# Gating one-hot tiles on ScalarE in every third group of four tokens

## The edit

In every third group (g = 2, 5, 8, ...) VectorE makes `hot1` as a plain one-hot tile for four tokens in one comparison, in place of four instructions that compare and multiply. ScalarE then multiplies the four 128 x 128 tiles in place with their gate columns, and TensorE waits for that semaphore instead of VectorE's. ScalarE's gating of group g + 1 stands in its program ahead of the copy of group g. An unused semaphore, `y_zero`, is dropped.

```diff
+GATED_EACH = 3
@@ TensorE
-            pe.wait_ge(sm["hot_dve"], g + 1)
+            if g % GATED_EACH == GATED_EACH - 1:
+                pe.wait_ge(sm["hot_gated"], g // GATED_EACH + 1)
+            else:
+                pe.wait_ge(sm["hot_dve"], g + 1)
             for j in range(TOK4):
                 a = te.matmul(bank[:, j * P:(j + 1) * P], hot2[:, r, j, :], hot1[:, r, j, :], start=True, stop=True)
@@ ScalarE
+        def gate_hot(g):
+
+            if g < GROUPS4 and g % GATED_EACH == GATED_EACH - 1:
+                ac.wait_ge(sm["hot_dve"], g + 1)
+                for j in range(TOK4):
+                    t0 = g * TOK4 + j
+                    a = se.activation(hot1[:, g % HOT_SLOTS, j, :], hot1[:, g % HOT_SLOTS, j, :], ACT.Copy, scale=sel_t[:, 0, t0:t0 + 1])
+                a.then_inc(sm["hot_gated"], 1)
+
         for g in range(GROUPS4):
+            gate_hot(g + 1)
             stage_out(g)
@@ VectorE
-            for j in range(TOK4):
-                a = ve.tensor_scalar(hot1[:, r, j, :], iota128[:], sel_t[:, 1, t0 + j:t0 + j + 1], sel_t[:, 0, t0 + j:t0 + j + 1],
-                                     ALU.is_equal, ALU.mult)
+            if g % GATED_EACH == GATED_EACH - 1:
+                a = ve.tensor_tensor(hot1[:, r], iota128[:].unsqueeze(1).to_broadcast([P, TOK4, P]),
+                                     sel_t[:, 1, t0:t0 + TOK4].unsqueeze(2).to_broadcast([P, TOK4, P]), ALU.is_equal)
+            else:
+                for j in range(TOK4):
+                    a = ve.tensor_scalar(hot1[:, r, j, :], iota128[:], sel_t[:, 1, t0 + j:t0 + j + 1], sel_t[:, 0, t0 + j:t0 + j + 1],
+                                         ALU.is_equal, ALU.mult)
             a.then_inc(sm["hot_dve"], 1)
```

More of the change, by code:

```diff
@@ L128, in program @@
                "conv_inv pool_mm pool_scaled p_hi p_lo c_hi c_lo ln_y ln_sig ln_out gates merge_p merge_c merge_add m_hi m_lo x_mix")
-    semaphores("q_out h_mm h_tok scores route soft_e soft gated sel_mm sel_t gate_tok hot_dve hot_mm staged")
-    semaphores("gelu weighed act_hi act_lo row_used dot_gelu dot_weight y_zero y_act y_dve y_turn bias_mm bias_row x_peer gain_f")
+    semaphores("q_out h_mm h_tok scores route soft_e soft gated sel_mm sel_t gate_tok hot_dve hot_gated hot_mm staged")
+    semaphores("gelu weighed act_hi act_lo row_used dot_gelu dot_weight y_act y_dve y_turn bias_mm bias_row x_peer gain_f")
     semaphores("ffn_g ffn_silu ffn_u ffn_m f_hi f_lo x_ffn x_norm v_out qk_out lam lam_exp score_mm biased neg_max prob "
```

## The computation

```python
cand_idx = (i1[..., :, None] * N_KEYS + i2[..., None, :]).reshape(PEER_CHUNK, PEER_HEADS, -1)
top_s, pos = lax.top_k(cand, PEER_TOPK)
experts = jnp.take_along_axis(cand_idx, pos, axis=-1)
gate = jax.nn.softmax(top_s.astype(jnp.float32), axis=-1).astype(hc.dtype)
u = jnp.take(expert_u, experts, axis=0)
act = jax.nn.gelu(jnp.einsum('chkd,cd->chk', u, hc))
v = jnp.take(expert_v, experts, axis=0)
return jnp.einsum('chk,chkd->cd', gate * act, v)
```

## The kernel as it stood

| | before |
|---|---|
| median of three runs | 2637.68 us |
| the profiled execution: its own time, its span | 2644.83 us, 2643.0 us |
| TensorE matmul busy | 2552.2 us (97%) |
| VectorE busy | 1870.6 us (71%) |
| ScalarE busy | 976.0 us (37%) |
| GpSimd busy | 567.5 us (21%) |
| first and last matmul of the one-hot tiles (L525) | 608.8 and 795.8 us |

### Its profile

The page is one execution under the profiler, slowest core; times in us unless marked ns, Lnnn a source line. Parts: engine busy times, 40 slices in busy tenths (PEclk is TensorE's granted clock), DMA queues, the critical chain, the costliest instruction groups (busy, mean ns, idle before and its releaser), DMA issues. The chain is left out here.

```text
span 2643.0 us, 31827 instructions
## 1 busy us (share of the span) xinstructions
PE 2552.2 (97%) x12221; PEld 2151.6 (81%) x12221; DVE 1870.6 (71%) x3424; ACT 976.0 (37%) x1313; POOL 567.5 (21%) x431
## 2 busy tenths in 40 slices
PE   5999899999999999999999999999999988999997
PEld 3887699899999888888888887888887655788886
DVE  7997899798994888888888887554333757544423
ACT  3233333336773333333333335323223433323321
POOL 0000155551001444444433432000020202000000
PEclk8999999999999999999999999999999999999999
DMA  7522544746667999999999992222332311223221
GB/s 283 181 88 97 192 130 139 151 153 219 238 226 269 309 334 326 333 333 333 356 396 390 385 373 96 96 96 96 96 111 95 86 43 40 96 96 96 96 96 47
DMA packets 165879, 503.14 MB, mean 190 GB/s; under 512 B 17313, under 2 KB 60961, under 8 KB 163937
## 3 DMA queue, kind: packets, MB, share of 16 engines
q1 hardware_dynamic: 102320, 304.60, 34.0%
q0 software_dynamic: 39648, 140.30, 15.4%
q10 hardware_dynamic: 23760, 56.22, 5.8%
HBM read 458.15 MB, written 42.89 MB: 190 GB/s over the span
## 5 line engine op out<-in xcount | busy, mean ns | idle before, releaser
L347 PE MATMUL bank<-h_hi,w_hi 128*128 128x512 f32 (+1 forms) x2336 | 876.1, 375 | 23.8 <-DVE h_lo L1169 9.7
L349 PE MATMUL bank<-h_hi,w_lo 128*128 128x512 f32 (+1 forms) x2336 | 858.9, 368 | 0.0
L348 PE MATMUL bank<-h_lo,w_hi 128*128 128x512 f32 (+1 forms) x2336 | 858.6, 368 | 0.0
L1134 DVE TENSOR_TENSOR w_lo<-raw,w_hi 128x1024 fp32r<-128x1024 f32 x423 | 519.0, 1230 | 367.1 <-ACT w_hi L730 364.0
L730 ACT CAST w_hi<-raw 128x1024 fp32r<-128x1024 f32 x480 | 502.5, 1049 | 624.1 <-PE bank L349 567.9
L347 PEld LDWEIGHTS bank<-h_hi,w_hi 128*128 128x128 f32 x2336 | 442.6, 189 | 89.8 <-issue 21.6
L348 PEld LDWEIGHTS bank<-h_lo,w_hi 128*128 128x128 f32 x2336 | 442.3, 189 | 52.6 <-issue 1.0
L349 PEld LDWEIGHTS bank<-h_hi,w_lo 128*128 128x128 f32 x2336 | 441.4, 189 | 53.1
L347 PE MATMUL bank<-w_hi,act_hi 128*128 128x512 f32 x768 | 303.4, 395 | 3.1 <-DVE act_lo L1450 2.7
L349 PE MATMUL bank<-w_hi,act_lo 128*128 128x512 f32 x768 | 299.4, 390 | 0.0
L348 PE MATMUL bank<-w_lo,act_hi 128*128 128x512 f32 x768 | 299.3, 390 | 0.0
(11 more groups left out here) (242 smaller groups left out, 2752.9 us busy)
## 6 DMA issues: line engine op xcount, KB each, us to landing
raw<-expert_u_dram SPq DMA_DIRECT2D x128, 512.0 KB, 4.7
raw<-expert_v_dram SPq DMA_DIRECT2D x128, 512.0 KB, 9.1
raw<-ffn_gate_up_dram SPq DMA_DIRECT2D x88, 512.0 KB, 3.3
raw<-w_in_dram SPq DMA_DIRECT2D x52, 512.0 KB, 3.3
raw<-ada_w_dram SPq DMA_DIRECT2D x48, 512.0 KB, 5.1
g_scratch<-stage ACTq DMA_DIRECT2D x12, 2048.0 KB, 6.7
g_tile<-g_scratch SPq DMA_DIRECT2D x16, 1536.0 KB, 17.1
raw<-ffn_down_dram SPq DMA_DIRECT2D x44, 512.0 KB, 3.3
```

The lines of the kernel that those rows point to most:

```text
L347: te.matmul(out, a_hi, b_hi, start=start, stop=False)
L348: te.matmul(out, a_hi, b_lo, start=False, stop=False)
L349: te.matmul(out, a_lo, b_hi, start=False, stop=stop).then_inc(sm["blocks"], 1)
L1134: ve.tensor_tensor(w_lo[:, k % SPLIT_SLOTS, :], raw[:, i % RAW_SLOTS, :], w_hi[:, k % SPLIT_SLOTS, :].bitcast(F32), ALU.subtract).then_inc ...
```

## Forecast, written ahead of the run

TensorE was taken to bound the one-hot stage: VectorE's saving counted 0, waits for ScalarE's gating cost 24 us, cut to 20 us by earlier starts, taking 2638 us to 2658 us, range 2645 to 2670.

## On the chip

New time over old: 1.0087, so slower.

The changed kernel takes 2664.05 us (median of 4 runs, 2661.3 to 2666.59) against 2640.05 us for the kernel before (4 runs). The ratio is 1.0087, with a 95% interval of 1.0074 to 1.0101: slower by 24.0 us.

The account below looks back on a forecast made before the run.

Parts of the forecast that it names:

- VectorE's shorter group is worth nothing: One-hot stage, 609 to 796 us: TensorE sets about 1.95 us a group, so VectorE's saving counts as 0.
- The scaled 128x128 copies cost about 1.35 us for four: ScalarE in the one-hot stage: 128 added scaled copies at 0.33 us each, 1.35 us a gated group, 42 us in all.
- ScalarE overflows by 6 us even with perfect packing: One-hot stage: 42 us of added copies exceed ScalarE's only spare time, its 36.4 us of waiting for TensorE.
- Walking through ScalarE's program: One-hot stage, twelve groups with four gatings: ScalarE's lateness stalls TensorE about 3 us, eight times, 24 us.
- Some of it is regained: One-hot stage: copies started earlier win back part of the 24 us of TensorE stalls, leaving 20 us.
- Nothing later gives it back: Behind the one-hot stage: the 20 us loss stays in full, because TensorE is the bound there as well.

## Afterwards

### Why the prediction was right

The prediction was 2658 us (2645 to 2670), slower with 0.87; measured were 2664.05 us, 24.0 us over the kernel before. The main cause is that TensorE waits for the tiles that ScalarE multiplies with their gates (the gating), while ScalarE, in its program order, is still at the cast, the gelu and the DMA issue of the up-projection. Of the 25.1 us by which the stage grew, 14.5 us stand at the groups whose gating comes right behind these, and 5.2 us at those with one bank copy between. With one group in four gated right behind them the kernel takes 2698.14 us, with one in four gated two groups further on, the same work, 2643.87 us, and the kernel before 2641.63 us beside them. With all 128 scaled copies added to the old kernel but read by nobody it takes 2640.2 us.

- *VectorE's shorter group is worth nothing, because TensorE sets the pace and never waits.* Right. With the cheap comparison alone, and no gating anywhere, the time was 2640.23 us for 2639.42 (ratio 1.0002). VectorE had been busy 30.00 us of 30 in the stage, which looks like a bound; but TensorE was too, with no wait in front of its matmuls, and that is the row that decides.
- *The scaled 128x128 copies cost about 1.35 us for four.* Nearly right: 394 ns each, and four in a row 1.27 us. The Trainium skill, in "ScalarE: Activation LUTs", section "What ACT_TABLE_LOAD costs", gives 186 ns + 0.833 ns a column, 93 ns more for each pointer operand, and an overlap of 93 ns between neighbours. By these figures one scaled copy of 128 columns is an estimated 386 ns and four are about 1.27 us; the trace agrees with both.
- *ScalarE overflows by 6 us even with perfect packing, 42 us of copies for 36.4 us of waiting.* Wrong as a reason, and harmless only because it set no term of the sum. The same copies added where nobody waits for them cost nothing: ScalarE's wait for TensorE shrank to 7.6 us and did not run out. The copies' 40.9 us of recorded time raised ScalarE's busy time in the stage by only 29.4 us (135.1 to 164.5), because recorded times of neighbours overlap.
- *Walking through ScalarE's program gives stalls of 1.7, 0, 0.6 and 0.8 us in twelve groups.* Right in kind and nearly in size. The starts of the matmuls show 1.58 or 2.05 us at the gating right behind cast and gelu, 0 at the next, 0.15 to 0.36 at every second one of the third kind and 0 at the others, and 0.50 or 1.06 at the fourth: 20.5 us in the stage where the walk gave 24.
- *Some of it is regained, so 20 us.* This is the step that was mis-sized. The runs show nothing regained behind a held group: to the 20.5 us came 1.6 us in the groups right behind the held ones (0.1 us each) and 3.4 us at the half clock after two of the waits, and the first two groups lost 0.5 us less than before. The plain walk, 24 us, would have been the better figure, but by luck: its stalls were 3.5 us too long in all, and it did not contain the terms that made up for them.
- *Nothing later gives it back.* Right: from the end of the stage to the first transpose of the peer output it is 804.6 us before and 805.0 us after.

The order was tested directly. Putting each gating ahead of the cast instead of behind it, with no work changed, brought the kernel to 2652.15 us, 10.5 us over the 2641.63 us of the kernel before by the medians and 9.5 us by the ratio. In its profiled execution the stage was 12.0 us longer than before. 9.5 us of that are small losses of 0.17 to 1.07 us at gated groups, the larger ones where one to three bank copies stand between the cast and the gating, and most of the rest is 0.1 us in each group behind one. Whether gating still earlier, with more than three slots for the tiles, would remove these too was not tried.

### What to carry to other kernels

Before handing a step of the bounding engine's operand to an engine with "idle time", look at what stands in front of it in that engine's program when the operand is due, not at its busy share: the same 96 operations cost 2 us or 56 us by position. The 128 copies that nobody waited for were free here; where the bounding engine waited for them, each lateness was paid in full. And two engines that are both busy 30 of 30 us need not be two bounds: relieving VectorE alone gained nothing, and TensorE, which takes its tiles, had shown no wait for them.

### What the runs showed of the hardware

- Short stops of TensorE can be followed by a stretch at half clock, though it is busy nearly all the time around them. In the changed kernel two of the 8 longest waits were (both of 1.88 us, the granted clock 0.50 for about three microseconds behind them, 1.7 us lost each); with one group in four gated right behind the cast it was seven of 23. All nine came after a wait of 1.88 us or more, none after one of 1.42 us, and five waits of 1.89 or 1.90 us were not followed by one. What tells these apart the runs don't show.
- The Trainium skill, in "PSUM — Partial Sum Buffer", section "Engine vs sequencer instructions", says that the queues of ScalarE, VectorE and GpSimd are strictly first in, first out. The timeline agrees for ScalarE: the tiles of group 41 were ready for the gating from 692.4 us on, and it began at 696.24 us, 3.8 us later, behind a bank copy, the cast and the gelu that stand ahead of it in the program; it was not drawn ahead even while ScalarE stood idle before the bank copy, until 692.84 us.
- A wait of TensorE costs more than its recorded length. In the changed kernel a recorded 1.42 us is 1.58 us between the starts of the groups, 1.88 us is 2.05 us, and the group behind takes 0.1 us more as well.
- A DMA issue on ScalarE's queue shows as 0.33 us in its own row and delays the next operation of the engine by 0.40 to 0.45 us (0.45 us before the cast behind L916, the issue of a finished chunk; 0.40 us before the gating behind L858, the issue of the gelu result). Every second of the long waits has such an issue of a finished chunk ahead of it, and is about 0.46 us longer (1.88 us for 1.42 us).
